# A one-layer conformer and mixture-of-experts block on one core: VectorE's order at a quarter's border, residuals through TensorE, identity products in TensorE's gaps

## The chip, the cores and the metric

The kernel runs on one core of a Trainium2 chip. The metric is the device time of one execution in microseconds, as the median of several runs; before the change it is 992.56 us over 3 runs (990.86 to 993.32). TensorE has two clock levels, 1.2 and 2.4 GHz; the profile calls the granted share 0.5 and 1.0.

## The reference, cut to what matters

1024 tokens of width 1024, one layer, so the context stream doesn't reach the output. All in float32:

```
mod = silu(c) @ w_ada + b_ada            # six rows: sh1, sc1, ga1, sh2, sc2, ga2
h = rmsnorm(x, g_mix_pre) * (1 + sc1) + sh1
a, gt = split(h @ w_in + b_in, 2)
u = depthwise_conv(a * sigmoid(gt), w_dw) + b_dw        # 31 taps along the tokens
y = silu(layernorm(u)) @ w_out + b_out
x = x + ga1 * rmsnorm(y, g_mix_post)
t = rmsnorm(x, g_ffn_pre) * (1 + sc2) + sh2
f = grouped_moe(t)                       # 16 experts in 4 groups, 2 experts per token
x = x + ga2 * rmsnorm(f, g_ffn_post)     # the output
```

## The kernel before, in words

The program is written engine by engine, each engine's instructions in the order of the code, with semaphores between them; no scheduler moves anything. A matrix product is split into three products of reduced-precision parts: an upper half ("hi", made by ScalarE) and a lower half ("lo", made by VectorE as the difference), so a projection's weights exist as `wi_hi` and `wi_lo`.

**Prologue.** VectorE sums the first two modulation rows over the rows of `w_ada` (L1196, L1199, `acc01`); TensorE starts with the bias of the two rows (L1755) and sums over partitions with a matrix of ones (L1760). VectorE and ScalarE take the result (L1202, L920) to gain and shift token tile 0; TensorE turns the tile (`turn_h`, L1774), ScalarE and VectorE split it in halves, and the projection begins.

**Quarters.** The 1024 channels go in four quarters q. In each, TensorE runs `project(q, i)` for 8 token tiles i: 24 products of 512 columns (L1791 to L1793). VectorE takes each out of PSUM with the bias (`evacuate`, L1280, three PSUM banks in turn), ScalarE makes the sigmoid, VectorE the product (`gate`, L1251). From quarter 1 on, TensorE also runs the convolution of the quarter before (`conv`, L1827) in two-group portions, with matrices that GpSimd builds from the taps (`make_m`, L704), after turning its input (`turn`, L1813). Quarter 0 also has the remaining tiles' gain (`gained`, L1221), shift on GpSimd (L695) and split (`h_lo`, L1227).

**Beside it** VectorE sums one further modulation row per quarter in 16 steps `weigh(q, n)` (L1269, L1272). Their weights come by `load_ada(q, n)` on SP into two buffers, so load n waits for weighing n - 2. When all 16 are done TensorE's `total(q, h)` (L1802) sums over partitions and VectorE's `summed_row` stores it. SP, one queue in the order of its code, also loads the next quarter's weights (after their `wi_lo`), biases and taps, and writes zeros to the result rows `f_rows` (`zero_f`, L496). At the border from q to q + 1, ScalarE makes the four parts of the next `wi_hi` (L908) and VectorE those of `wi_lo` (`split_lo`, L1209); part k is needed by the k-th pair of the next projection's steps.

**After the quarters** come the output projection with tokens' norms (L1884 to L1886, `turn_h2` L1894, router product `route` L1902), then the routing: a long chain on VectorE (L1494 and around) in which TensorE takes part twice, for prefix sums (L1930, L1933) and slots (L1941). Then the expert loop over supertiles of up to 256 rows: gate and up (L1977 to L1982), down (L2001 to L2003), scaled rows added to `f_rows` by indirect DMA. When all are added, SP reads `f_rows` back (L641, in loads of 1, 1, 2 and 4 tiles), ScalarE squares and sums (L1180), GpSimd makes the factor (L881, L883), VectorE scales (L1742) and adds the residual (L1745), and SP stores the tile (L645).

Of the kernel before, what the change touches and what calls it, by code (L numbers as in the profile page):

```python
# [20 lines left out]
P = 128  # L21
D = 1024
S = 1024
NT = S // P
# [24 lines left out]
CHUNKS = 6  # L49
RING = 4  # L50
KB = 1024
DG = D + NE
# [7 lines left out]
def dit_layer(nc, x, c, w_ada, b_ada, g_mix_pre, g_mix_post, g_ffn_pre, g_ffn_post,  # L60
# [3 lines left out]
    with ctx:  # L64
# [310 lines left out]
        fg_done = sem("fg_done")  # L375
        o_done = sem("o_done")
        stored = sem("stored")

# [24 lines left out]
        MODB = 7  # L403
        DN, TR = 4, 6
        PZ, PY, PH, PR = 0, 2, 4, 6

# [6 lines left out]
        def _(sp):  # L413
# [84 lines left out]
            for q in range(NQ):  # L498
# [6 lines left out]
                for n in range(2 * KT):  # L505
                    if q == 0 and n >= 8:
                        zero_f(n - 8)
                    if q == 0 and n == 2:
# [133 lines left out]
            out_t = out.rearrange("b (a i) d -> (b a) i d", i=NT)  # L642
            for i in range(NT):
                sp.wait_ge(o_done, i + 1)
                sp.dma_start(out_t[:, i, :], x1[:, i, :]).then_inc(stored, 16)  # L645
            sp.wait_ge(h2_stored[0], ONE_DMA + 16 * (NT // 2))
            sp.wait_ge(h2_stored[1], ONE_DMA + 16 * (NT // 2))
# [239 lines left out]
        def _(act):  # L887
# [285 lines left out]
            with act.Else():  # L1173
                y_0(0, w.c, last_st, last_st)

            for i in range(NT):
                act.wait_ge(fl[min(i, 2) if i < 4 else 3], 16)
                if i > 0:
                    act.wait_ge(sqf_done, i)
                act.activation(junk3[:, :], f_all[:, i, :], ACT.Square, scale=D ** -0.5,  # L1180
                               accum_out=sf[:, 0, i:i + 1]).then_inc(sqf_done, 1)


        @block.vector
        def _(dve):
# [128 lines left out]
            for i in range(NT):  # L1314
                if i + 3 < NT:
                    gained(i + 3)
                if i + 2 < NT:
                    h_lo(i + 2)
                evacuate(0, i)
                if i >= 1:  # L1320
                    gate(0, i - 1)
                    weigh(0, 2 * i - 2)
                    weigh(0, 2 * i - 1)
            for k in range(4):
                split_lo(1, k)
            gate(0, NT - 1)
            weigh(0, 2 * NT - 2)
            weigh(0, 2 * NT - 1)
            dve.wait_ge(f_zeroed, 16 * NT)
            for q in range(1, NQ):  # L1330
                p = q - 1
                for i in range(NT):
                    if i > 0:
                        weigh(q, 2 * i - 2)
                    if i > 1:
                        weigh(q, 2 * i - 1)
                    if i == NT - 1 and q < NQ - 1:
                        split_lo(q + 1, 0)
                        split_lo(q + 1, 1)
                    evacuate(q, i)  # L1340
                    if i < 2:
                        summed_row(p, i)
                    if i == 1:
                        weigh(q, 1)
                    if i == 6:
                        row_of(p)
# [393 lines left out]
            for i in range(NT):  # L1740
                dve.wait_ge(rf_done, i + 1)
                dve.scalar_tensor_tensor(out=f_all[:, i, :], in0=f_all[:, i, :], scalar=sf[:, 2, i:i + 1], in1=g3[:, :],  # L1742
                                         op0=ALU.mult, op1=ALU.mult).then_inc(fg_done, 1)
                dve.wait_ge(fg_done, i + 1)
                dve.tensor_tensor(x1[:, i, :], x1[:, i, :], f_all[:, i, :], ALU.add).then_inc(o_done, 1)  # L1745


        @block.tensor
        def _(pe):
# [3 lines left out]
            for sec in (1, 0):  # L1753
                for h in range(2):
                    pe.matmul(ps[:, 2 * sec + h, :], ones[0:1, :], mod_row[0:1, sec, 512 * h:512 * h + 512],  # L1755
                              start=True, stop=False)
            pe.wait_ge(acc1_done, KT)
            for sec in (1, 0):
# [3 lines left out]
                last.then_inc(ada1_mod, 1)  # L1762

            pe.wait_ge(mod1_done, 1)
            pe.wait_ge(shift_row, 1)
# [70 lines left out]
            for q in range(1, NQ):  # L1836
                for i in range(NT):
                    project(q, i)
                    if i < 2:
                        total(q - 1, i)  # L1840
                    if i == 0:
# [80 lines left out]
            with pe.Fori(0, NT // 2 - 1) as t:  # L1922
                step(2 * t + 1, 1, False, False)
                step(2 * t + 2, 0, False, False)
            step(NT - 1, 1, False, True)
            turn_h2(NT - 1, 1)
            route(NT - 1)

            pe.wait_ge(route_chain, marks["chosen"])
            pe.matmul(ps[:, PZ, 0:NE * (NT + 1)], tri[:, :], m9[:, :, :].rearrange("p t e -> p (t e)"),  # L1930
                      start=True, stop=False, skip_group_check=True)
            for t in range(NT):
                last = pe.matmul(ps[:, PZ, NE * (t + 1):NE * (NT + 1)], ones_r[:, :],  # L1933
                                 m9[:, t:t + 1, :].to_broadcast([P, NT - t, NE]),
                                 start=False, stop=(t == NT - 1), skip_group_check=True)
            last.then_inc(pos_done, 1)

            for j in range(2 * NT):
                if j % (NT // 2) == 0:
                    pe.wait_ge(route_chain, marks["slots", j // (NT // 2)])  # L1940
                last = pe.matmul(ps[:, PZ + 1, 0:2 * NSTC], oh_p[:, j, :], oh_t[:, j, :],  # L1941
                                 start=(j == 0), stop=(j == 2 * NT - 1))
            last.then_inc(slots_done, 1)


# [130 lines left out]
            with pe.If(st > NE):  # L2076
# [4 lines left out]
                pe.wait_ge(tables, 1)  # L2081
            w = Step(pe, last_st)
            pe.wait_ge(hetl_done, w.cn)
            with pe.If(w.h > 0):
                down_halves(3 * st, w.c)
                down_tiles(1, 3 * st, w.c + 1, (0, 1, 2, 3))
            with pe.Else():
                down_tiles(0, 3 * st, w.c, (0, 1, 2, 3))


# [32 lines left out]
```

## Time and profile before

| What | Value |
|---|---|
| median of 3 runs | 992.56 us (990.86 to 993.32) |
| the profiled execution's own time | 993.02 us |
| its span | 991.3 us |
| mean granted clock | 0.933 |
| PE busy | 829.3 us (84%) |
| PEld (weight loads) busy | 682.9 us (69%) |
| DVE busy | 575.2 us (58%) |
| POOL busy | 400.4 us (40%) |
| ACT busy | 393.0 us (40%) |
| chain that ended last | PE 61%, DMA 14%, DVE 10%, issue 5%, POOL 4% |

PE is TensorE, DVE VectorE, ACT ScalarE, POOL GpSimd and SP the queue engine. Busy shares are averages over stages: in the quarters TensorE works almost without a gap, in the prologue, the routing and at the end it waits. The granted clock before the first change on record, about 42 us, stands as 1.00 whatever it was; there the durations tell.

### The profile page before, as it was taken

The page shows a single profiled execution, that of the slowest core. Times are in us where ns is not written, and L with a number is a line of the kernel's source. Part 1 is how long each engine was busy: PE and PEld are TensorE (multiplying, and loading weights), DVE is VectorE, ACT ScalarE, POOL GpSimd, SP SyncE. Part 2 cuts the span into 40 slices and gives each one's busy share as a digit, 9 for nine tenths or more (in the row PEclk, how much of TensorE's full clock was granted, in tenths as well). Part 3 has the DMA queues.
Part 4 walks back from the last instruction along what each step waited for, and adds up shares of the span by engine and source line. Part 5 has one row for each costly group of instructions (what it writes and reads, how often), then busy time and mean ns, then how long its engine had stood idle before and what let it go on. Part 6 is the DMA issues. An engine that isn't in the chain of part 4 may idle for free.

```text
span 991.3 us, 14571 instructions
## 1 busy us (share of the span) xinstructions
PE 829.3 (84%) x4081; PEld 682.9 (69%) x4082; DVE 575.2 (58%) x679; ACT 393.0 (40%) x514; POOL 400.4 (40%) x355
## 2 busy tenths in 40 slices
PE   2399699999999799996348999999999999988830
PEld 1187488888788678885336787787787787766720
DVE  2767645657657744444765877565445445366707
ACT  1141201202102444452226877474544444456703
POOL 3055234344336413133024777453434244255526
PEclk9989799999999899998568999999999999999965
DMA  8645823423422511134827999977766576584347
GB/s 305 279 176 139 303 66 80 157 79 104 126 71 72 174 43 64 66 130 180 326 66 270 342 368 359 340 292 283 232 211 225 193 224 212 204 302 117 102 109 283
DMA packets 53081, 190.18 MB, mean 192 GB/s; under 512 B 18089, under 2 KB 18729, under 8 KB 37425
## 3 DMA queue, kind: packets, MB, share of 16 engines
q1 hardware_dynamic: 45602, 169.51, 47.6%
q0 software_dynamic: 6400, 20.11, 8.7%
q8 instruction: 21, 0.34, 0.1%
q10 hardware_dynamic: 1040, 0.07, 0.1%
q14 instruction: 18, 0.15, 0.0%
HBM read 168.60 MB, written 24.22 MB: 195 GB/s over the span
## 4 chain that ended last, share of the span: by engine, by line
PE 61%; DMA 14%; DVE 10%; issue 5%; POOL 4%; ACT 2%; SPq 2%; POOLq 1%; DVEq 0%; ACTq 0%
PE ps L1827 7%; DMA raw_gu<-in_w_up 6%; PE ps L1791 5%; PE ps L1793 5%; PE ps L1792 5%; PE ps L1884 3%; PE ps L2001 3%; PE ps L1886 3%; PE ps L1885 3%; PE ps L1977 3%; PE ps L2002 3%; PE ps L2003 3%; PE ps L1982 3%; PE ps L1981 3%; PE ps L1979 3%
## 5 line engine op out<-in xcount | busy, mean ns | idle before, releaser
L1068 ACT ACTIVATE pr_hi<-raw_gu 128x1024 fp32r (+1 forms) x128 | 132.2, 1057 | 85.1 <-PE ps L1982 51.9
L704 POOL TENSOR_TENSOR mx<-taps,eye 128x640 f32<-128x640 f32 x64 | 103.5, 1642 | 135.7 <-PE ps L1827 135.5
L1479 DVE TENSOR_TENSOR pr_lo<-raw_gu,pr_hi 128x1024 fp32r<-128x1024 f32 x96 | 115.6, 1245 | 60.1 <-ACT pr_hi L1068 58.5
L783 POOL TENSOR_TENSOR pr_lo<-raw_gu,pr_hi 128x1024 fp32r<-128x1024 f32 x32 | 82.8, 2587 | 114.2 <-ACT pr_hi L1068 107.5
L1791 PE MATMUL ps<-wi_hi,sp_hi 128*128 128x512 f32 x256 | 104.6, 409 | 11.0 <-DVE wi_lo L1209 8.6
L1476 DVE TENSOR_TENSOR pr_lo<-raw_d,pr_hi 128x1024 fp32r<-128x1024 f32 x48 | 71.2, 1516 | 59.9 <-ACT pr_hi L1062 59.9
L1793 PE MATMUL ps<-wi_hi,sp_lo 128*128 128x512 f32 x256 | 101.7, 397 | 0.0
L1792 PE MATMUL ps<-wi_lo,sp_hi 128*128 128x512 f32 x256 | 101.5, 396 | 0.0
L1062 ACT ACTIVATE pr_hi<-raw_d 128x1024 fp32r (+1 forms) x64 | 67.2, 1061 | 65.4 <-PE ps L1982 64.2
L1977 PE MATMUL ps<-pr_hi,xt_hi 128*128 128x512 f32 x176 | 72.0, 409 | 18.9 <-POOL pr_lo L783 10.3
L2001 PE MATMUL ps<-pr_hi,het_hi 128*128 128x512 f32 x176 | 73.2, 416 | 13.6 <-issue 5.3
L952 ACT ACTIVATE pre<-pre 128x256 f32<-128x256 f32 x32 | 13.3, 415 | 177.1 <-DVE pre L1280 177.1
L1272 DVE SCALAR_TENSOR_TENSOR acc<-ada_stage,silc,acc 128x512 f32<-128x512 f32 x56 | 71.1, 1302 | 12.1 <-DMA ada_stage<-in_w_ada 12.0
L1827 PEld LDWEIGHTS ps<-mx,ut 128*128 128x128 f32 x640 | 74.8, 192 | 4.1 <-issue 2.6
L1827 PE MATMUL ps<-mx,ut 128*128 128x128 f32 x640 | 75.8, 275 | 0.0
L780 POOL TENSOR_TENSOR pr_lo<-raw_d,pr_hi 128x1024 fp32r<-128x1024 f32 x16 | 38.7, 2416 | 82.4 <-ACT pr_hi L1062 82.4
L2002 PE MATMUL ps<-pr_lo,het_hi 128*128 128x512 f32 x176 | 70.4, 400 | 0.0
L2003 PE MATMUL ps<-pr_hi,het_lo 128*128 128x512 f32 x176 | 70.1, 398 | 0.0
L1982 PE MATMUL ps<-pr_hi,xt_lo 128*128 128x512 f32 x176 | 69.6, 396 | 0.0
L1981 PE MATMUL ps<-pr_hi,xt_lo 128*128 128x512 f32 x176 | 69.4, 394 | 0.0
L1979 PE MATMUL ps<-pr_lo,xt_hi 128*128 128x512 f32 x176 | 69.4, 394 | 0.0
L1980 PE MATMUL ps<-pr_lo,xt_hi 128*128 128x512 f32 x176 | 69.4, 394 | 0.0
(226 smaller groups left out, 1677.3 us busy)
## 6 DMA issues: line engine op xcount, KB each, us to landing
raw_d<-in_w_down SPq DMA_DIRECT2D x32, 1024.0 KB, 7.1
raw_gu<-in_w_gate SPq DMA_DIRECT2D x32, 1024.0 KB, 6.6
raw_gu<-in_w_up SPq DMA_DIRECT2D x32, 1024.0 KB, 7.0
ada_stage<-in_w_ada SPq DMA_DIRECT2D x64, 256.0 KB, 2.7
stage<-in_w_in SPq DMA_DIRECT2D x8, 1024.0 KB, 7.3
ada_first<-in_w_ada SPq DMA_DIRECT2D x3, 2048.0 KB, 15.3
xv<-in_x SPq DMA_DIRECT2D x4, 1024.0 KB, 16.1
f_rows<-zrow SPq DMA_DIRECT2D x8, 512.0 KB, 4.7
```

The source lines that it names most:

```text
L704: pool.tensor_tensor(mx[:, n % MSLOTS, :, :].rearrange("p d (i c) -> p d i c", i=NT), taps[:, q % 2, g, :].rearrange("p (d i) -> p d i", d ...
L1068: act.activation(pr_hi[:, slot_, :].rearrange("p (g n) -> p g n", g=2), raw_gu[:, bass.ds(q, 1), :, k, :].rearrange("p o g n -> p (o g) n" ...
L1479: dve.tensor_tensor(pr_lo[:, slot_, :].rearrange("p (g n) -> p g n", g=2), raw_gu[:, bass.ds(q, 1), :, k, :].rearrange("p o g n -> p (o g) ...
L1791: pe.matmul(o, sp_hi[:, k, tok], wi_hi[:, k, :], start=(k == 0), stop=False)
L1792: pe.matmul(o, sp_hi[:, k, tok], wi_lo[:, k, :], start=False, stop=False)
L1793: last = pe.matmul(o, sp_lo[:, k, tok], wi_hi[:, k, :], start=False, stop=(k == KT - 1))
L1827: last = pe.matmul(o, ut[:, b % 2, g, 2 * PAD - d:2 * PAD - d + P], mx[:, m % MSLOTS, d, :], start=(d == 0), stop=(d == ND - 1), skip_grou ...
L1977: pe.matmul(g, xh, pr_hi[:, sl, 0:F], start=first, stop=False)
L1982: return pe.matmul(up, xl, pr_hi[:, sl, F:], start=False, stop=end)
L2001: pe.matmul(o, het_hi[:, b, k, :], pr_hi[:, k, cols], start=(k == 0), stop=False)
L2002: pe.matmul(o, het_hi[:, b, k, :], pr_lo[:, k, cols], start=False, stop=False)
L2003: return pe.matmul(o, het_lo[:, b, k, :], pr_hi[:, k, cols], start=False, stop=(k == FT - 1))
```

## The change

Three groups of edits, and no other function is touched.

First, VectorE's order around the border from quarter 0 to quarter 1. Splits 0 and 1 of the next weights now stand ahead of the last tile's evacuation, with weighing 9 between them; weighings 10 to 15 stand behind all four splits and the last gate; `total(0, h)` and its `summed_row` move from behind tiles 0 and 1 of the next quarter to behind tiles 1 and 2, and that quarter's weighings are dealt out anew (two or three per tile from tile 2 on). SP starts the zero stores three loads earlier.

Second, at the end tiles 0, 2, 4 and 6 no longer get their residual on VectorE: TensorE adds `x1` (`residual`) and the scaled expert sum (`add_ffn`) in PSUM with an identity as moving or fixed operand, ScalarE copies the sum to `x1` (`summed_out`), and SP stores the tiles in turn.

Third, `spin(n)` issues n products of the identity with itself into an unused PSUM bank, at seven places of TensorE's order.

```
+W_LATE = 10
+        SUM_BANK = (0, 2, 6, 4)
...
-                    if q == 0 and n >= 8:
-                        zero_f(n - 8)
+                    if q == 0 and 5 <= n < 5 + NT:
+                        zero_f(n - 5)
...
-            for i in range(NT):
-                sp.wait_ge(o_done, i + 1)
+            for i in range(0, NT, 2):
+                sp.wait_ge(oa_done, i // 2 + 1)
                 sp.dma_start(out_t[:, i, :], x1[:, i, :]).then_inc(stored, 16)
+                sp.wait_ge(o_done, i // 2 + 1)
+                sp.dma_start(out_t[:, i + 1, :], x1[:, i + 1, :]).then_inc(stored, 16)
...
+            def summed_out(i):
+                b0 = SUM_BANK[i // 2]
+                act.wait_ge(turned_sum, i // 2 + 1)
+                act.activation(x1[:, i, :], ps[:, b0:b0 + 2, :].rearrange("p b n -> p (b n)"),
+                               ACT.Copy).then_inc(oa_done, 1)
...
                                accum_out=sf[:, 0, i:i + 1]).then_inc(sqf_done, 1)
+                if i >= 3 and i % 2 == 1:
+                    summed_out(i - 3)
+            summed_out(NT - 2)
...
+                if i == NT - 1:
+                    split_lo(1, 0)
+                    weigh(0, W_LATE - 1)
+                    split_lo(1, 1)
                 evacuate(0, i)
                 if i >= 1:
                     gate(0, i - 1)
-                    weigh(0, 2 * i - 2)
-                    weigh(0, 2 * i - 1)
-            for k in range(4):
-                split_lo(1, k)
+                    for n in (2 * i - 2, 2 * i - 1):
+                        if n < W_LATE - 1:
+                            weigh(0, n)
+            split_lo(1, 2)
+            split_lo(1, 3)
             gate(0, NT - 1)
-            weigh(0, 2 * NT - 2)
-            weigh(0, 2 * NT - 1)
-            dve.wait_ge(f_zeroed, 16 * NT)
+            for n in range(W_LATE, 2 * NT):
+                weigh(0, n)
+            def weighed_before(q, i):
+                if q == 1:
+                    return ((), (), (0,), (2, 3), (4, 5, 6), (7, 8, 9), (10, 11), (12, 13))[i]
+                return ((), (0,))[i] if i < 2 else (2 * i - 2, 2 * i - 1)
...
+                t0 = 1 if q == 1 else 0
...
-                    if i < 2:
-                        summed_row(p, i)
-                    if i == 1:
+                    if t0 <= i < t0 + 2:
+                        summed_row(p, i - t0)
+                    if i == t0 + 1:
                         weigh(q, 1)
+                    if q == 1 and i == 1:
+                        dve.wait_ge(f_zeroed, 16 * NT)
...
-                dve.wait_ge(fg_done, i + 1)
-                dve.tensor_tensor(x1[:, i, :], x1[:, i, :], f_all[:, i, :], ALU.add).then_inc(o_done, 1)
+                if i % 2 == 1:
+                    dve.wait_ge(fg_done, i + 1)
+                    dve.tensor_tensor(x1[:, i, :], x1[:, i, :], f_all[:, i, :], ALU.add).then_inc(o_done, 1)
...
+            def spin(n):
+                for _ in range(n):
+                    pe.matmul(ps[:, MODB, 0:P], ident[:, :], ident[:, :], start=True, stop=True)
+            spin(45)
             pe.wait_ge(acc1_done, KT)
...
                 last.then_inc(ada1_mod, 1)
+            spin(8)
             pe.wait_ge(mod1_done, 1)
...
-                    if i < 2:
-                        total(q - 1, i)
+                    t0 = 1 if q == 1 else 0
+                    if t0 <= i < t0 + 2:
+                        total(q - 1, i - t0)
...
             step(NT - 1, 1, False, True)
+            spin(30)
             turn_h2(NT - 1, 1)
+            spin(4)
             route(NT - 1)
+            spin(30)
             pe.wait_ge(route_chain, marks["chosen"])
...
             last.then_inc(pos_done, 1)
+            spin(30)
...
             last.then_inc(slots_done, 1)
+            spin(34)
...
             w = Step(pe, last_st)
+            def residual(j):
+                for h in range(2):
+                    pe.matmul(ps[:, SUM_BANK[j] + h, :], ident[:, :], x1[:, 2 * j, 512 * h:512 * h + 512],
+                              start=True, stop=False, skip_group_check=True)
+            def add_ffn(j):
+                pe.wait_ge(fg_done, 2 * j + 1)
+                for h in range(2):
+                    last = pe.matmul(ps[:, SUM_BANK[j] + h, :], ident[:, :], f_all[:, 2 * j, 512 * h:512 * h + 512],
+                                     start=False, stop=True, skip_group_check=True)
+                last.then_inc(turned_sum, 1)
+            pe.wait_ge(x1_done, NT)
+            residual(0)
+            residual(1)
             pe.wait_ge(hetl_done, w.cn)
...
                 down_tiles(0, 3 * st, w.c, (0, 1, 2, 3))
+            residual(2)
+            pe.wait_ge(y0_done, ONE + w.cn)
+            pe.wait_ge(y1_done, ONE + w.cn)
+            residual(3)
+            for j in range(NT // 2):
+                add_ffn(j)
```

TensorE in the prologue before, from the bias rows (L1755) over the sums (L1760) and tile 0's transposes (L1774) to the first projection:

```order
L1755 MATMUL ps<-mod_row,ones 128x512 x4
L1760 MATMUL ps<-acc_72,ones 128x512 x4
L1774 MATMUL ps<-ident,xv 128x128 x8
L1791 MATMUL ps<-wi_hi,sp_hi 128x512
L1792 MATMUL ps<-wi_lo,sp_hi 128x512
```

and the same place now (L1784 is the old L1755, L1795 the old L1760, L1810 the old L1774, L1789 is `spin`):

```order
L1784 MATMUL ps<-mod_row,ones 128x512 x4
L1789 MATMUL ps<-ident 128x128 x45
L1795 MATMUL ps<-acc_72,ones 128x512 x4
L1789 MATMUL ps<-ident 128x128 x8
L1810 MATMUL ps<-ident,xv 128x128 x8
L1827 MATMUL ps<-wi_hi,sp_hi 128x512
```

The identity products stand ahead of the sums, which wait for VectorE, and ahead of the transposes, which wait for tile 0.

VectorE at the border before, from the weighings of tile 6 on (`acc` is a weighing, `pre` an evacuation, `u` a gate, `wi_lo` a split, `total_row` a `summed_row`):

```order
L1272 SCALAR_TENSOR_TENSOR acc<-ada_stage,silc,acc 128x512 x2
L1280 TENSOR_TENSOR pre<-ps,bin_row 128x512
L1251 TENSOR_TENSOR u<-pre 128x16x16
L1272 SCALAR_TENSOR_TENSOR acc<-ada_stage,silc,acc 128x512 x2
L1209 TENSOR_TENSOR wi_lo<-stage,wi_hi 128x1024 x4
L1251 TENSOR_TENSOR u<-pre 128x16x16
L1272 SCALAR_TENSOR_TENSOR acc<-ada_stage,silc,acc 128x512 x2
L1280 TENSOR_TENSOR pre<-ps,bin_row 128x512
L1298 COPY total_row<-ps 1x512
```

and now, from the gate of tile 6's turn on (L1225 is the old L1209, L1288 the old L1272, L1296 the old L1280, L1267 the old L1251, L1314 the old L1298):

```order
L1267 TENSOR_TENSOR u<-pre 128x16x16
L1225 TENSOR_TENSOR wi_lo<-stage,wi_hi 128x1024
L1288 SCALAR_TENSOR_TENSOR acc<-ada_stage,silc,acc 128x512
L1225 TENSOR_TENSOR wi_lo<-stage,wi_hi 128x1024
L1296 TENSOR_TENSOR pre<-ps,bin_row 128x512
L1267 TENSOR_TENSOR u<-pre 128x16x16
L1225 TENSOR_TENSOR wi_lo<-stage,wi_hi 128x1024 x2
L1267 TENSOR_TENSOR u<-pre 128x16x16
L1288 SCALAR_TENSOR_TENSOR acc<-ada_stage,silc,acc 128x512 x6
L1296 TENSOR_TENSOR pre<-ps,bin_row 128x512 x2
L1314 COPY total_row<-ps 1x512
```

Before, four weighings stand between the gate of tile 5 and the first split; now none does, six stand behind the last gate, and the first summed row comes after two evacuations of quarter 1.

TensorE behind the expert loop now (L390 reads the last supertile's word, L2129 is `residual`, L2143 the wait for the last turned rows, L2144 the branch to the last down projection):

```order
L2118 UNCONDITIONAL_BRANCH
L390 ISA
L390 TENSOR_LOAD words
L390 ISA x2
L2129 MATMUL ps<-x_57,ident 128x512 x4
L2143 ISA
L2143 REGISTER_ALU
L2143 ISA
L2143 REGISTER_ALU
L2143 ISA
L2144 COMPARE_AND_BRANCH
```

Before, no matrix product stood between the word's load and the branch; now two residuals do, behind the loop's end.

## Rows read from the trace of the kernel before

**Rows 1.** TensorE's waits, 0 to 470 us, then 470 to 992: total, times, longest

```profile
PE ps L1760 <- DVE acc L1199: 12.6, 1, 12.6
PE ps L1791 <- DVE wi_lo L1209: 8.6, 1, 8.6
PE ps L1894 <- DVE h L1470: 8.4, 1, 8.4
...
PE ps L1956 <- issue: 9.2, 1, 9.2
PE ps L1941 <- DVE oh_p L1494: 8.2, 1, 8.2
PE ps L1930 <- DVE m L1494: 7.6, 1, 7.6
```

**Rows 2.** Timeline, 0 to 110 us: start, duration; and line L1760: ns min/median/max

```profile
16.76 7.16 PE L1755 MATMUL ps<-mod_row,ones 1*128 1x512 f32 x8 [16.76 <-DMA mod_row<-in_g_mix_pre]
...
26.75 9.72 DVE L1199 SCALAR_TENSOR_TENSOR acc<-ada_first,silc,acc 128x2048 f32<-128x2048 f32 x4 [0.16 <-DMA ada_first<-in_w_ada]
...
36.53 6.55 PE L1760 MATMUL ps<-acc,ones 128*128 128x512 f32 x8 [12.61 <-DVE acc L1199]
...
45.62 1.94 PE L1774 MATMUL ps<-ident,xv 128*128 128x128 f32 x8 [2.54 <-DVE xv L1234]
...
56.37 2.40 POOL L695 TENSOR_TENSOR xv<-xv,mod_row 128x1024 f32<-128x1024 f32 x1 [1.40 <-DVE xv L1221]
...
59.19 1.04 PE L1774 MATMUL ps<-ident,xv 128*128 128x128 f32 x8
...
L1760 PE MATMUL ps<-acc,ones x8: 593/1061/1223, 36.5 to 42.5; 128*128 128x512 f32 x8
```

**Rows 3.** The chain that ended last, in order of time: start, us

```profile
83.53 3.45 DMA ada_stage<-in_w_ada
...
106.79 4.01 DMA ada_stage<-in_w_ada
111.49 1.23 DVE wi_lo L1209
...
120.69 0.95 PE ps L1802 x2
...
128.14 0.95 PE ps L1802 x2
...
325.81 8.95 PE ps L1827 x80
```

**Rows 4.** Lines L1272 and L1209: ns min/median/max

```profile
L1272 DVE SCALAR_TENSOR_TENSOR acc<-ada_stage,silc,acc x56: 731/1383/1770, 76.1 to 312.0; 128x512 f32<-128x512 f32 x56
...
L1209 DVE TENSOR_TENSOR wi_lo<-stage,wi_hi x16: 1216/1222/2294, 46.6 to 245.5; 128x1024 fp32r<-128x1024 f32 x16
```

**Rows 5.** The same chain, output projection's end and routing

```profile
443.31 1.69 PE ps L1902 x16
...
467.36 1.99 PE ps L1894 x8
...
470.44 3.61 PE ps L1902 x16
```

**Rows 6.** Timeline of the routing: no bracket, no idle time before

```profile
484.37 0.17 DVE L1566 COPY cnt<-ps 128x16 f32<-128x16 f32 x1
...
495.73 0.21 DVE L1498 TENSOR_SCALAR dest<-ps 128x48 int32<-128x48 f32 x1
```

**Rows 7.** The end: branch L2076, timeline, chain, stores (count, KB, us to landing)

```profile
L2076 PEldq COMPARE_BRANCH  x1: 3746/3746/3746, 938.3 to 938.3; - x1
...
944.07 0.79 PE L2001 MATMUL ps<-pr_hi,het_hi 128*128 128x512 f32 x1 [4.82 <-issue]
...
986.98 1.22 DVE x L1745
...
out<-x SPq DMA_DIRECT2D x8, 512.0 KB, 2.6
```

More of the change, by code:

```diff
@@ L376, in dit_layer @@
         o_done = sem("o_done")
+        turned_sum = sem("turned_sum")
+        oa_done = sem("oa_done")
         stored = sem("stored")
@@ L1321, in _ @@
                     gate(0, i - 1)
-                    weigh(0, 2 * i - 2)
-                    weigh(0, 2 * i - 1)
-            for k in range(4):
-                split_lo(1, k)
-            gate(0, NT - 1)
-            weigh(0, 2 * NT - 2)
-            weigh(0, 2 * NT - 1)
-            dve.wait_ge(f_zeroed, 16 * NT)
+                    for n in (2 * i - 2, 2 * i - 1):
[3 more added lines that the diff above has]
+            split_lo(1, 3)
+            gate(0, NT - 1)
+            for n in range(W_LATE, 2 * NT):
[4 more added lines that the diff above has]
+                return ((), (0,))[i] if i < 2 else (2 * i - 2, 2 * i - 1)
             for q in range(1, NQ):
                 p = q - 1
+                t0 = 1 if q == 1 else 0
                 for i in range(NT):
[L1333 to L1336, printed above, removed]
+                    for n in weighed_before(q, i):
+                        weigh(q, n)
                     if i == NT - 1 and q < NQ - 1:
```

## The prediction

> **What bounds the kernel now.** I read TensorE's waits first [rows 1]. Outside the expert stage TensorE is the engine that the others feed, so every wait there moves the end unless something else then comes last. Three kinds stand out: 12.6 us before the first real product (L1760), 8.6 us at the border from quarter 0 to quarter 1 (L1791, for the lower half of the next weights, written by VectorE), and 8.4, 7.6, 8.2 and 9.2 us in the routing. Next come the instructions in order of time [rows 2], where the reader is to see which chain runs from the modulation to the first projection, and that TensorE works there at half speed: eight passes of L1760 take 6.55 us, 0.82 each, where the two passes of L1802 over equally many columns later take 0.95 together [rows 3]. The chain of waits [rows 3] gives the border, and again two transposes and routing products that run at half speed after a wait [rows 5]. Last I read the end [rows 7].
>
> All times are on the profiled execution: span 991.3, its own time 993.02, which is 0.46 above the median 992.56.
>
> **Prologue.** spin(45) is 45 float32 products of 128x128, two passes each. 80 such passes take 8.95 us at full speed, 0.112 each [rows 3], so 0.224 at half speed. They start when L1755 ends, 16.76 + 7.16 = 23.9 [rows 2]. The trace has no identity product of this kind; the nearest rows are those same passes and L1760, dense float32 work too. What TensorE spent at half speed before the clock rose: nearly all of L1760 (about 6 us; one of its passes, 593 ns, is fast [rows 2]) and, at the border, (120.69 - 112.86) less the 5.5 of a projection at full speed, lost at half rate, so 4.7 us [rows 3]. With 4.7 to 6 us at half speed the spins end at 23.9 + 90 x 0.112 + 2.35 to 3 = 36.3 to 37.0. VectorE's sums are ready at 26.75 + 9.72 = 36.5 [rows 2]: they fit, or cost 0.5. If they never raise the clock they end at 23.9 + 20.2 = 44.1 and cost 7.6; that is the other end.
> Then L1760 takes 3.5 instead of 6.55 (-3.1) and the first transposes 1.04 instead of 1.94 (-0.9) [rows 2]; spin(8) needs 1.8 and fits the 2.5 us between. Behind that VectorE is late by 0.2, since the split of the first weights stands ahead of the lower half of the first tile: -3.8. I count nothing for a first projection at full speed: the third tile's shift on GpSimd ends at 56.37 + 2.40 = 58.8, and its transposes already start at 59.19 [rows 2], so a faster first tile would wait there. Bounds: -4.4 to -3.0.
>
> **Border.** The work is re-ordered, nothing goes. In the clock of before: VectorE now does the first split when ScalarE's upper half is ready, about 103.5, while GpSimd builds its matrices; a split takes 1.22 alone and up to 2.29 beside GpSimd [rows 4], so it ends by 105.7. Then one weighing (0.73 to 1.77 [rows 4]), the second split at about 107.6, about 1 us of evacuation and gate, and splits three and four at 109.9 and 111.2. The zero stores, begun three loads earlier on SP, stand ahead of a weighing load just where the last tile's gain waits behind it (the load of 83.53 landed after 3.45, one beside zero stores after 4.01 [rows 3]; a whole store ahead may cost 1.4): I take 1.0, so the last projection of quarter 0 ends at 105.2 instead of 104.2, hidden behind the first split. The projection of the next quarter follows the splits and ends 1.4 after the fourth, at 112.6, at full speed, since no wait in it is long. Eight transposes (1.0) and the second projection (5.5) end at 119.1. What is late next is the sum L1802, moved behind this second projection: it waits for weighings 10 to 14, done after the gate at 111.6. Loads 12 and 14 are each issued when the weighing two before is done: 112.35 + 3.1 + 0.75 + 3.1 + 0.75 = 120.05 with a load of 3.1. The sum ends at 121.0; the same point in the work was 128.14 before [rows 3]: -7.1. With loads of 4.0 it is -5.3, with 2.6 and no extra delay -8.2. Later quarters keep 2 weighings per tile, at most 3, with one load awaited, under the 7.7 us of a tile; three PSUM banks let the evacuation be two tiles late.
>
> **Routing.** spin(30) takes 6.7 and spin(34) 7.6 us at full speed, in gaps of 8.4, 7.6, 8.2 and 9.2 [rows 1]; spin(4), 0.9, fits the copy of 1.0 that the route awaits. So the transposes L1894 take 1.0 instead of 1.99 and L1902 1.69 instead of 3.61 [rows 5]: -2.7 with 0.2 for what the copy leaves over. The position sums and slot products gain nothing: VectorE reads them at 484.37 and 495.73 straight after its own work [rows 6]. Nor do the experts' first products: about 4.6 us pass between the turned rows and them. Bounds: -4.1 (if the clock holds until there) to -1.0.
>
> **Last down projection.** Before it TensorE idles 4.82 us and then runs at half speed [rows 7]. residual(0) and residual(1), eight passes of 512 columns, 3.5 us at full and 6.8 at half speed, are put ahead of it. But the row of line 2076 is a branch of TensorE's own sequencer that took 3.75 us and ended at about 942.0; the residuals stand behind it and behind the register loads, so they start near 943.4 and cannot fill the gap. They then replace 0.7 us of waiting, delay the projection by 3.5 to 6.8, and give it full speed earlier. From 943.4: 3.5 + 5.5 plus half of the slow stretch (0 to 6 us) ends between 952.4 and 955.4, against 952.7. I take +1.2.
> The Trainium skill, "Runtime: NRT & Kernel Launch", section "Instruction fetch mechanics", says that a taken branch to a target outside the instructions at hand must fetch them first. By that rule the gap stays whatever is put behind the branch, +1.2 as taken; if the 4.82 us were a wait for VectorE instead, the residuals would fill it and the term would be about -3. The 3.75 us of the branch agrees with the rule.
>
> **Tail.** VectorE loses four additions of 1.23 [rows 7], 4.9 us, but every second tile now goes VectorE, TensorE (four passes, 1.7 at full and 3.4 at half speed), ScalarE copy 1.0, store. The last load of four tiles is not moved. I estimate tile 6 scaled at 983, summed at half speed by 986.4, copied by 987.5, and stores 6 and 7 issued together; before, the last was issued alone at 986.98 + 1.22 = 988.2 and such a store lands in 2.6 [rows 7]. Two together land about 1 later: -0.5 on balance. With full speed -2.3; if ScalarE's squares are held up behind its waits, +0.6.
>
> **Sum.** -3.8 - 7.1 - 2.7 + 1.2 - 0.5 = -12.9: 980.1 from 993.02, and 979.7 set to the median. The expert stage takes the shift as it stands: its loads restart only when its own products free buffers.
>
> **Rivals.**
> (1) The clock holds at places where I let it fall: experts' start -1.4, last projection -1.5 against my +1.2, additions -1.8: 975. For: a run's idle stretches fall differently. Against: TensorE idles 4 us or more at each.
> (2) The border's wait moves to the sum: loads of 4.0 or more and splits at 2.29 throughout: the border gives 3.5 instead of 7.1: 983.3. For: loads beside zero stores took 4.01. Against: the zero stores are past by then.
> (3) The spins do not raise the clock. Then the prologue costs 7.6 + 1.1, each of the four long spins takes 13.4 to 15.2 in gaps of 7.6 to 9.2, some 20 in all with the short one; -7.1 stays: 993.0 + 8.7 - 7.1 + 20 + 0.7 = 1015. It decides once the overshoot passes the 13 us that the rest gives, so only if the spins stay slow for good. Against: L1760, float32 too, has one pass of 593 ns among passes of 1061 [rows 2], so such work does raise the clock.
> (4) The gains are hidden, since the experts wait for weights anyway: 993. Against: before the experts start, transfers stand still.
>
> **How the numbers follow.** Forecast 0.61, its own range 976 to 984; (1) 0.15; (2) 0.15; (3) 0.05; (4) 0.04. The range of 8 in 10 takes in (1) and (2): 974.5 to 985.5. A difference below 0.3% (3 us) can't be told from none here. Faster 0.92, same 0.03, slower 0.05.
>
> **What would show it.** L1760's passes at 0.43 and the first projection near 46; TensorE's wait for the lower half below 2 us at the border, and a wait of about 1 at the sum; L1894 at 1.0 and L1902 at 1.7 in the routing, with no wait of VectorE for TensorE there; the residuals starting after the long branch; the last additions at 0.43 or 0.85 a pass. A border that still idles over 4 us, or a spin that is still running when its data are ready, would make the prediction wrong.

## The result, and the profile after

| What | Before | After |
|---|---|---|
| median of 20 runs | 992.89 us | 990.87 us (ratio 0.9978, interval 0.9967 to 0.9988) |
| profiled execution's own time | 993.02 us | 990.78 us |
| its span | 991.3 us | 989.1 us |
| mean granted clock | 0.933 | 0.960 |

The change gains 2.0 us where 12.9 were forecast; the time lies above the range. One of the 20 runs of the changed kernel took 4939 us; the ratio leaves it out, and without it the median is 990.78 us.

TensorE's waits of the changed kernel answer to [rows 1] (what waited, for whom: total, times, longest). L1863 is the old L1827, L1970 the old L1930, L1982 the old L1941:

```profile
PE ps L2136 <- DVE f_all L1770: 17.6, 4, 12.6
...
PE ps L1863 <- ACT ut L952: 4.3, 1, 4.3
...
PE ps L2129 <- issue: 3.3, 1, 3.3
...
PE ps L1982 <- DVE oh_p L1522: 2.3, 1, 2.3
PE ps L1931 <- DVE h L1498: 1.6, 1, 1.6
PE ps L1970 <- DVE m L1522: 0.8, 1, 0.8
...
PE ps L1827 <- DVE wi_lo L1225: 0.3, 1, 0.3
```

The 12.6 us of the prologue are gone, the 8.6 at the border are 0.3, the long waits of the routing are filled with identity products. L2136 costs nothing by itself: these are the sums at the end, waiting for the rows to come back. But there is one wait that the kernel before did not have: the convolution (L1863) waits 4.3 us for ScalarE's copy `ut` of its turned input. The chain that ended last shows what stands behind it (start, us, what):

```profile
107.73 1.34 DVE acc L1288 x2
109.09 2.71 DMA ada_stage<-in_w_ada
111.82 0.76 DVE acc L1288
112.60 0.33 SPq L470
112.97 6.26 DMA bin_row<-in_b_in
119.25 0.70 DVE pre L1296
119.98 0.42 ACT pre L958
120.39 0.49 ACT ut L952
120.93 4.13 PE ps L1863 x20
...
131.50 2.43 PE ps L1863 x20
```

Read it upwards from L1863. ScalarE can't copy the turned tile until it has done the sigmoid of quarter 1's first tile, which stands ahead of it in ScalarE's order. The sigmoid waits for VectorE's evacuation L1296, and that for quarter 1's bias row. SP loads the bias behind all weighing loads of quarter 0, and the last of these waits for a weighing (111.82) that the change has put behind the four splits and the gate. So the bias is issued at 112.97, takes 6.26 us beside two 1 MB weight loads, and when the convolution may start at last its 20 products take 4.13 instead of 2.43 us: the granted clock is 0.5 from 121.3 to 124.7.

The stages by TensorE's first and last products, in us; before is the mean of three traces, after of two, with their extremes:

| Stage | Before | After | Difference | Forecast |
|---|---|---|---|---|
| start to first projection | 49.7 (49.4 to 49.9) | 46.1 (45.9 to 46.2) | -3.6 | -3.8 |
| quarter 0 | 54.1 (53.8 to 54.3) | 56.9 (56.8 to 57.0) | +2.9 | together -7.1 |
| border, to the second convolution portion's end | 35.1 (35.0 to 35.3) | 31.5 (30.7 to 32.3) | -3.6 | |
| rest of the quarters | 198.9 | 198.9 | 0 | 0 |
| output projection | 119.2 (119.0 to 119.4) | 119.9 (119.1 to 120.6) | +0.7 | 0 |
| routing, to the first expert's products | 53.1 | 50.6 | -2.5 | -2.7 |
| experts | 429.7 (428.9 to 430.4) | 431.5 (431.1 to 432.0) | +1.8 | 0 |
| last down projection | 13.0 (12.7 to 13.4) | 14.2 (14.1 to 14.3) | +1.2 | +1.2 |
| tail | 38.6 | 39.0 | +0.4 | -0.5 |

The sum of the differences is -2.7. Of the 10.2 us that are missing, 6.3 are missing at quarter 0 and the border, 1.8 in the experts, and the rest in small pieces elsewhere.

### The profile page after: what moved, and what is told of

Same layout as the page of the kernel before. It is cut to its first block, busy times and chain, and to the rows that moved or that the text cites. A ratio compares the mean times of both kernels' runs of the same rounds, so it can differ in the third digit from the quotient of the medians.

```text
span 989.1 us, 15361 instructions
## 1 busy us (share of the span) xinstructions
PE 889.0 (90%) x4475; PEld 731.1 (74%) x4476; DVE 568.6 (57%) x675; ACT 397.2 (40%) x518; POOL 396.1 (40%) x355
## 4 chain that ended last, share of the span: by engine, by line
PE 64%; DVE 7%; issue 5%; POOL 5%; ACT 3%; DMA 3%; POOLq 1%; DVEq 0%; ACTq 0%; SPq 0%
PE ps L1863 7%; PE ps L1827 4%; PE ps L1828 4%; PE ps L1829 4%; PE ps L2019 4%; PE ps L2020 3%; PE ps L2021 3%; PE ps L2022 3%; PE ps L2024 3%; PE ps L2043 3%; PE ps L2023 3%; PE ps L2045 3%; PE ps L2044 3%; PE ps L1921 3%; PE ps L1923 3%
## 5 line engine op out<-in xcount | busy, mean ns | idle before, releaser
L1827 PE MATMUL ps<-wi_hi,sp_hi 128*128 128x512 f32 x256 | 104.1, 407 | 2.7 <-DVE sp_lo L1243 2.4
L2019 PE MATMUL ps<-pr_hi,xt_hi 128*128 128x512 f32 x176 | 72.7, 413 | 19.6 <-POOL pr_lo L789 10.1
L1863 PEld LDWEIGHTS ps<-mx,ut 128*128 128x128 f32 x640 | 76.3, 195 | 9.2 <-ACT ut L952 5.2
L1863 PE MATMUL ps<-mx,ut 128*128 128x128 f32 x640 | 77.5, 279 | 4.3 <-ACT ut L952 4.3
L2043 PE MATMUL ps<-pr_hi,het_hi 128*128 128x512 f32 x176 | 72.2, 410 | 8.9 <-POOL pr_lo L786 5.6
L1288 DVE SCALAR_TENSOR_TENSOR acc<-ada_stage,silc,acc 128x512 f32<-128x512 f32 x56 | 68.2, 1247 | 16.2 <-DMA ada_stage<-in_w_ada 16.2
L2020 PE MATMUL ps<-pr_hi,xt_hi 128*128 128x512 f32 x176 | 70.3, 399 | 0.0
```

Source lines behind the costliest of these rows:

```text
L1827: pe.matmul(o, sp_hi[:, k, tok], wi_hi[:, k, :], start=(k == 0), stop=False)
L1863: last = pe.matmul(o, ut[:, b % 2, g, 2 * PAD - d:2 * PAD - d + P], mx[:, m % MSLOTS, d, :], start=(d == 0), stop=(d == ND - 1), skip_grou ...
L2019: pe.matmul(g, xh, pr_hi[:, sl, 0:F], start=first, stop=False)
L2020: pe.matmul(up, xh, pr_hi[:, sl, F:], start=first, stop=False)
L2043: pe.matmul(o, het_hi[:, b, k, :], pr_hi[:, k, cols], start=(k == 0), stop=False)
```

## The experiments

Each edit stands against the changed kernel unless it says otherwise, and each time against runs of the kernel before on the same chip in the same session (992.5, 993.2 and 992.9 us in the three sessions). Where two changed kernels are compared, the difference by the ratios counts more than that of the medians, since they often ran on different chips.

### The bias row earlier

```
-                if q < NQ - 1:
+                    if q == 0 and n == 12:
+                        load_bin(1)
+                    load_ada(q, n)
+                if 0 < q < NQ - 1:
                     load_bin(q + 1)
```

> The changed kernel, but SP loads the second quarter's bias row ahead of load 12 of the weighings, not behind load 15. Theory A (the border's gain is lost to the bias row: it is issued at 112.97, behind loads that wait for VectorE's weighings, lands about 119.2, and the first evacuation of quarter 1, ScalarE's sigmoid and copy of the turned tile, and the convolution stand behind it): the bias is issued near 105 and has landed when weighing 15 ends, so the evacuation goes at 116.4 instead of 119.25, the convolution at 118 instead of 120.9, and its first 20 products take 2.5 instead of 4.1 since the clock doesn't fall: 4.4 less, 986.5 us. Rival B (the copy of the turned tile or the weighings set the convolution in any case): under 1 us less at that place, 990. Rival C (the border's gain comes, but the experts' weight loads take it back): 4.4 less at the border and 990.5 in all.

Measured: 984.48 us, ratio 0.9923 (0.9902 to 0.9945), against 0.9978 for the changed kernel. SP, VectorE and ScalarE at the border (start, us, engine; in the bracket the idle time before; L954 copies the turned tiles, L960 is the sigmoid):

```profile
104.50 0.33 SPq L455 DMA_DIRECT2D bin_row<-in_b_in  x1
...
115.68 1.28 DVE L1298 TENSOR_TENSOR pre<-ps,bin_row 128x512 f32<-128x512 f32 x2
...
116.40 0.42 ACT L960 ACTIVATE pre<-pre 128x256 f32<-128x256 f32 x1 [11.48 <-DVE pre L1298]
116.73 1.06 ACT L954 ACTIVATE ut<-ps 128x512 f32<-128x512 f32 x2
```

The bias is issued 8.5 us earlier, VectorE evacuates as soon as its last weighing is done, and TensorE's wait for `ut` falls from 4.3 to 1.1 us, with no half speed behind it. The border takes 27.2 us instead of 31.5, 4.3 less where 4.4 were expected. The whole gains 6.4 us by the medians and 5.5 by the ratios; in its trace 1.4 us of that stand in quarter 0 (55.5 us, 56.9 in the changed kernel), where the clock did not fall. Theory A holds; rivals B and C fall, since the gain is at the border and reaches the end.

### The first evacuation ahead of the last weighings

With the bias early, and:

```
-            for n in range(W_LATE, 2 * NT):
+            for n in range(W_LATE, 12):
                 weigh(0, n)
+            evacuate(1, 0)
+            for n in range(12, 2 * NT):
+                weigh(0, n)
...
-                    evacuate(q, i)
+                    if q > 1 or i > 0:
+                        evacuate(q, i)
```

> e1_bias_early, and VectorE takes the first tile of quarter 1 out of PSUM behind weighing 11, not behind weighing 15. Theory A (with the bias early the border is down to what TensorE needs: in e1 the convolution begins 2.1 us after the second projection of quarter 1, of which the sum takes 0.9): the evacuation goes near 109, the convolution begins at the sum's end, 1 us earlier than in e1, 983.5 us. Rival (something else, the sum's last weighing, is as late as the evacuation): no change, 984.5.

Measured: 983.27 us, ratio 0.9884 (0.9866 to 0.9902). VectorE's row:

```profile
109.20 0.69 DVE L1298 TENSOR_TENSOR pre<-ps,bin_row 128x512 f32<-128x512 f32 x1 [0.37 <-DMA bin_row<-in_b_in]
```

The evacuation goes at 109.20, TensorE's wait for `ut` is gone, and the border takes 26.0 us, 1.1 less than in the run before, as theory A had it. In the time the size of the step is not settled: it is 1.2 us by the medians and 3.9 by the ratios, whose intervals just touch. From the first projection to the end of the border it is 81.4 us, against 89.1 before: -7.8 where -7.1 was forecast for what the change alone gave only -0.8.

### The border as before

VectorE's order, the place of the sums and the zero stores as in the kernel before; identity products and tail as changed.

```
-                if i == NT - 1:
-                    split_lo(1, 0)
-                    weigh(0, W_LATE - 1)
-                    split_lo(1, 1)
...
+            for k in range(4):
+                split_lo(1, k)
             gate(0, NT - 1)
```

> The changed kernel with VectorE's border, the sums' place and the zero stores as before; the identity products and the tail as changed. Theory A (after the lost wait the reordering is still worth something): TensorE stands again about 8 us at the border, and convolution and all behind it come 2 to 3 us later than in the changed kernel: 993.5 us. Rival (the reordering is worth nothing or costs, since the wait only moved from the weights to the convolution's input): 990.5 us or less. Rival D (the earlier zero stores are what delays the last tile of quarter 0): the wait of the last transposes for GpSimd goes back from 2.4 to about 1 us here.

Measured: 989.82 us, ratio 0.9978 (0.9967 to 0.9990), the same as the changed kernel. TensorE's waits at the projection and the transposes (here L1819 is the first projection product, L1802 the transposes):

```profile
PE ps L1819 <- DVE wi_lo L1225: 8.8, 1, 8.8
PE ps L1802 <- POOL xv L701: 2.5, 2, 1.5
```

The old wait of 8.8 us is back and the kernel is no slower: the rival holds, the reordering as it stands is worth nothing. It moved the wait from the weights to the convolution's input and paid for it in quarter 0, which takes 54.0 us here and 56.9 in the changed kernel. Rival D fits too: of the two waits for GpSimd the longer, 1.5, is an earlier tile's, and that of the last tile is back to 1.0 us.

### The zero stores as before

On the best kernel of these (bias early, first evacuation early, tail of before):

```
-                    if q == 0 and 5 <= n < 5 + NT:
-                        zero_f(n - 5)
+                    if q == 0 and n >= 8:
+                        zero_f(n - 8)
```

> e6_evac_old_tail with the zero stores where they stood before (from load 8 on, not from load 5). In all kernels with the changed border TensorE's lead shrinks from 4.0 us to 2.6 at the transposes of tile 7, and with the old border it does not. Theory D (the zero stores ahead of the weighing loads delay VectorE and with it the gain of tile 7): the wait of these transposes for GpSimd goes from 2.3 to about 1 us, and 1.3 us less in all, 978.8 us. Rival (what delays that tile is VectorE's new order, or the later stores delay loads 12 to 15 instead): 980.1 or more.

Measured: 982.18 us, ratio 0.9890 (0.9874 to 0.9907), not faster than with the stores moved (980.07 us, ratio 0.9863, shown below). TensorE's waits, 50 to 140 us (L1808 are the transposes of quarter 0, L1836 the sum):

```profile
PE ps L1808 <- POOL xv L699: 1.6, 2, 1.0
...
PE ps L1836 <- DVE acc L1283: 1.4, 1, 1.4
```

Both halves of the expectation are right at once. The wait at tile 7 falls from 2.3 to 1.0, and quarter 0 takes 54.1 instead of 55.4 us; so the earlier stores do delay that tile by 1.3 us. But now they stand ahead of the last weighing loads, one of which lands after 4.06 us, and the sum waits 1.4 for its weighing: the border takes 27.4 instead of 26.0. Where the stores stand gains nothing, it only picks who waits.

### Without the prologue's products, without the routing's

```
-            spin(45)
...
-            spin(8)
```

> The changed kernel without the 45 and the 8 identity products of the prologue. Theory A (most of the prologue's 3.7 us is lost again before the border, where TensorE's lead shrinks from 4.0 us at tile 1 to 1.0 us at tile 7's products, because VectorE's weighings, which wait for loads, don't move with it): the first projection comes 3.7 us later, the border 1.0 later, 991.9 us. Rival (the prologue's gain arrives whole at the end): 994.5 us.

Measured: 993.44 us, ratio 1.0018 (1.0001 to 1.0035): 2.6 us over the changed kernel by the medians and 4.0 by the ratios. Theory A expected 1.0 and falls; the measure fits the rival, by which the 3.7 us arrive at the end. Its one trace doesn't serve for the 3.7 us: there the sums took 5.15 us, not 6.55 as in [rows 2], so the clock rose earlier by itself, and the first projection started at 47.3. In ten other traces, all with the products, it starts at 45.9 to 46.4, in three of the kernel before at 49.4 to 49.9.

```
-            spin(30)
             turn_h2(NT - 1, 1)
-            spin(4)
             route(NT - 1)
...
-            spin(30)
...
-            spin(30)
...
-            spin(34)
```

> The changed kernel without the 30, 4, 30, 30 and 34 identity products of the routing. Theory A (they are worth the 2.5 us by which the lead grows from the output projection's end to the first expert's products): 993.3 us, the transposes ahead of the last router product at half speed again, and the expert stage takes 425.5 us as in the other runs. Rival (the products ahead of the experts cost later what they give: of the 422.4 us that the expert stage took in the kernel before, all runs with them take 425.5): the expert stage is back at 422.4 here, 990.9 us, no change.

Measured: 993.69 us, ratio 0.9998 (0.9985 to 1.0010): 2.8 us over the changed kernel by the medians, 2.0 by the ratios. The transposes and the last router product in the routing without these products:

```profile
463.14 1.97 PE L1931 MATMUL ps<-ident,h 128*128 128x128 f32 x8 [8.40 <-DVE h L1498]
466.22 3.59 PE L1939 MATMUL ps<-rwt,h2t 128*128 128x16 f32 x16 [1.11 <-ACT h2t L1022]
```

and with them, in the changed kernel:

```profile
463.52 1.16 PE L1931 MATMUL ps<-ident,h 128*128 128x128 f32 x8 [1.62 <-DVE h L1498]
...
465.80 1.96 PE L1939 MATMUL ps<-rwt,h2t 128*128 128x16 f32 x16 [0.22 <-ACT h2t L1022]
```

1.97 and 3.59 become 1.16 and 1.96, and the stage takes 50.6 to 50.7 instead of 53.1 us in every trace with these products. Theory A holds. The rival falls: the experts take 431.8 us without these products too.

### The tail as before, and the first residuals later

All residuals on VectorE again, none on TensorE:

```
-                if i % 2 == 1:
-                    dve.wait_ge(fg_done, i + 1)
...
+                dve.wait_ge(fg_done, i + 1)
...
-            residual(0)
-            residual(1)
...
-            for j in range(NT // 2):
-                add_ffn(j)
```

> The changed kernel with the tail as before: all residuals on VectorE, none on TensorE. Theory A (the two traces differ by +0.7 from the last turned rows to the end of the last down projection, and by +0.3 from the loads of f to the end, so the edit costs): 989.9 us, last down projection at half speed again, 13.4 us from the last turned rows to its end instead of 14.1. Rival (the residuals on TensorE gain at the end, by 0.5 as predicted or more): 991.4 us or more.

Measured: 987.89 us, ratio 0.9958 (0.9941 to 0.9974): 3.0 less than the changed kernel by the medians, some 2 by the ratios. Theory A holds in its direction, the edit costs; from the last turned rows to the end of the last down projection it is 11.9 us, where 13.4 were expected.

```
-            residual(0)
-            residual(1)
             pe.wait_ge(hetl_done, w.cn)
...
+            residual(0)
+            residual(1)
             residual(2)
```

> The changed kernel with residuals 0 and 1 behind the last down projection, where TensorE idles some 16 us. Theory A (the residuals in front delay that projection by their 5 us at half speed and give back half of it through the clock): from the last turned rows to the projection's end 12.5 to 13.4 us instead of 14.0, 989.5 us. Rival (they cost nothing, since they raise the clock for the projection): 991 us or more.

Measured: 988.62 us, ratio 0.9949 (0.9934 to 0.9964): 2.3 us less than the changed kernel by the medians, 2.9 by the ratios. TensorE behind the expert loop in this kernel (L2043 is the first down product, L2129 the residuals):

```profile
940.27 0.79 PE L2043 MATMUL ps<-pr_hi,het_hi 128*128 128x512 f32 x1 [4.46 <-issue]
...
948.49 7.03 PE L2129 MATMUL ps<-x,ident 128*128 128x512 f32 x16
```

and in the changed kernel:

```profile
939.30 5.39 PE L2129 MATMUL ps<-x,ident 128*128 128x512 f32 x8 [3.27 <-issue]
944.13 0.80 PE L2043 MATMUL ps<-pr_hi,het_hi 128*128 128x512 f32 x1
...
950.00 3.59 PE L2129 MATMUL ps<-x,ident 128*128 128x512 f32 x8
```

Behind the projection the 16 passes cost nothing, since TensorE then waits 9.4 us for the returned rows anyway. Ahead of it 8 of them run mostly at half speed, 5.39 us, and what they give back (the projection takes 6.0 us, 8.6 before) is less. So theory A holds: from the last turned rows to the projection's end it is 12.8 us here. In all traces together it is 14.0 to 14.5 us in seven traces with the residuals ahead, and 11.9 to 13.4 in seven without. The new tail itself takes 37.6 to 40.5 us, the old one 38.5 to 39.4: no gain to be seen, and more spread.

### All together

Bias early, first evacuation early, tail of before, all identity products.

> e5_evac_early with the tail of before (no residual on TensorE). If the gains add up (e1 took 6.4 from the changed kernel, the old tail 3.0), 980.5 us. Rival (the old tail's gain in e3 lay in when the clock fell, not in the work): the same time as e5, 983.5 to 984.5.

Measured: 980.07 us, ratio 0.9863 (0.9845 to 0.9880). The gains add up to what was expected, 980.5; against the run with the tail as changed it is 3.2 us less by the medians and 2.1 by the ratios, so the rival, no change, falls. This is the fastest kernel of the study. That it lands within half a microsecond of the 979.7 predicted for another kernel is partly chance: it lacks the tail's edit and carries the experts' loss.

### Two more traces of the kernel before, one more of the changed

> The kernel before once more, for its trace. From the first expert's products to the last turned rows its trace has 428.6 us, every changed kernel with those tables 430.9 to 432.1. Theory E (that stretch differs by when the clock falls in it, and the one trace of before is a short one): 430 to 432 us here. Rival (the changed kernels really are slower there): 428.6 us again.

> The kernel before a third time, for the same question: theory E 430 to 432 us from the first expert's products to the last turned rows, its rival 428.6 us.

> The changed kernel once more, for its trace. Theory E: the same stretch is between 428.6 and 432 us; its rival 431.7 us again. At the border the bias row is issued near 113 and awaited to about 119.2 as before, and the convolution starts near 121, in either case.

From the first expert's products to the last turned rows: 428.9, 430.4 and 430.0 us in the kernel before, 432.0 and 431.1 in the changed one, 431.1 to 432.3 in the nine others. So neither answer holds whole: the first trace of before was a short one, but every changed kernel is still longer than all three, by 1.8 us on the mean. At the border the second trace of the changed kernel shows what the first did: the bias row is issued at 112.59 and takes 6.45 us, and the convolution starts at 120.73. Views of the expert window, the first of before, the second of before, the changed one (us, busy time of PE, PEld, DVE, ACT and POOL, granted clock, DMA share, GB/s):

```profile
510.38:939.26 428.88, 400.48 (x1816) 326.70 (x1816) 248.33 (x246) 249.24 (x273) 209.15 (x167) 0.98 0.73 250
```

```profile
509.97:940.35 430.38, 400.82 (x1816) 326.70 (x1816) 248.28 (x246) 249.08 (x273) 209.85 (x167) 0.98 0.73 249
```

```profile
504.06:936.03 431.97, 403.27 (x1816) 328.73 (x1816) 247.85 (x246) 249.21 (x273) 208.83 (x168) 0.97 0.73 248
```

With the same 1816 products TensorE is busy 2.4 to 2.8 us longer, and what is left of the window is 28.4 and 29.6 us before, 28.7 after: it does not wait more, it works more of the time at the lower clock. The granted clock stands at 0.5 for 16.5 to 16.9 us of this window in the three traces of before, and for 19.2 to 23.8 us in the eleven of changed kernels. The other changed kernels are busy 401.8 to 403.7 us. Why the clock is lower there stays open. It is not the routing's identity products, without which TensorE is busy 403.2 us, and none of the runs that leave out one group of the edits brings the old figure back.

## Why the prediction was wrong, step by step

**Prologue** (-3.8): right. L1795, the old L1760, has no wait left and takes 3.68 us:

```profile
23.84 12.83 PE L1789 MATMUL ps<-ident 128*128 128x128 f32 x90
26.72 9.72 DVE L1215 SCALAR_TENSOR_TENSOR acc<-ada_first,silc,acc 128x2048 f32<-128x2048 f32 x4 [0.16 <-DMA ada_first<-in_w_ada]
36.51 3.68 PE L1795 MATMUL ps<-acc,ones 128*128 128x512 f32 x8
```

The products end at 23.84 + 12.83 = 36.67, beside VectorE's 26.72 + 9.72 = 36.44, so they fit as worked out [rows 2], and the first projection starts 3.6 us earlier.

**Border** (-7.1): this step failed. The splits went as forecast: TensorE's wait for the lower half is 0.3 us, and the second projection of quarter 1 is 12.5 us ahead of its place before. What failed is the sentence "What is late next is the sum L1802". The sum was in time, TensorE did not wait at it; late was the bias row. The prediction named a border that still idles over 4 us as a sign of its being wrong, and the 4.3 us are that. The working followed TensorE's and VectorE's order and named SP's queue only for the zero stores and the weighing loads. It did not ask what else stands on SP behind the weighing loads that now wait longer. In the kernel before the same bias load was issued at 111.97, 1.0 us earlier, and nobody waited for it (timeline of SP and VectorE before):

```profile
111.97 0.50 SPq L451 DMA_DIRECT2D bin_row<-in_b_in  x1
...
120.90 0.69 DVE L1280 TENSOR_TENSOR pre<-ps,bin_row 128x512 f32<-128x512 f32 x1 [3.12 <-PE ps L1793]
```

The evacuation there waited for TensorE, 8.9 us after the bias was issued; the bias had landed after 5.7 us. Once TensorE was 11 us earlier, that cover was gone. The remark that three PSUM banks let the evacuation be two tiles late was true of PSUM and beside the point: the evacuation releases the sigmoid, and behind the sigmoid on ScalarE stands the copy that the convolution needs. With the bias moved the forecast comes true: quarter 0 and border together take 6.5 us less with that alone and 7.8 less with the evacuation too, both inside the bounds of -8.2 to -5.3.

The Trainium skill, "DMA: Bandwidth & Descriptors", section "Rules for kernel authors", advises to issue a transfer early and to wait for it late. By that rule the place in SP's order, and not the 6.26 us of the transfer, is what to mend, and the first experiment agrees: it moves the issue by 8.5 us and the wait for the bias is gone.

**Quarter 0** (+1.0, thought hidden): the size was nearly right, 1.3 us by the zero stores, but nothing hid it, since the splits no longer end last. Another 1.5 come from the clock. The transposes of tile 7 (L1810) wait 2.4 us for GpSimd, and the projection's products behind them take 0.63 us where they took 0.39:

```profile
86.82 0.39 PE L1829 MATMUL ps<-wi_hi,sp_lo 128*128 128x512 f32 x1
89.56 1.16 PE L1810 MATMUL ps<-ident,xv 128*128 128x128 f32 x8 [2.36 <-POOL xv L701]
...
90.95 0.63 PE L1828 MATMUL ps<-wi_lo,sp_hi 128*128 128x512 f32 x1
```

In the changed kernel's two traces and in two of the experiments the granted clock is 0.5 for 3.4 us at that wait, and quarter 0 takes 56.6 to 57.0 us. In five traces of the experiments with a wait of the same size the clock stays up, and it takes 55.1 to 55.5.

**Routing** (-2.7): right, -2.5; VectorE's chain reads the position sums and the slots as late as before.

**Last down projection** (+1.2): right, +1.2. TensorE's branch took 3.36 us, and the residuals started behind it, as told; they did not fill the gap.

**Tail** (-0.5): +0.4, within the bounds of -2.3 to +0.6. The parts came near what was worked out (the last sum takes 3.0 us where 3.4 were worked out, its copy 1.0):

```profile
980.61 2.99 PE ps L2136 x4
983.62 1.02 ACT x L1186
```

**Experts and output projection** (0): "The expert stage takes the shift as it stands" was wrong by 1.8 us, and the output projection took 0.7 more on the mean, from one of two traces, by the clock as well: the granted clock is 0.5 for 10.2 us there in that trace and for 6.8 in the other, as before.

**The rivals.** None of them was what happened. The second had the border's wait move, but to the sum, and at a price of 3.6 us; it moved to the convolution's input and cost 6.3. The fourth (gains hidden behind the experts' loads) gave the time nearest to the one measured, for a wrong reason: the gain of the bias row reached the end undiminished. The terms of the first rival add up to 974, not 975; nothing hangs on it.

## What to carry to other kernels

When an edit removes a long wait, list everything that the waiting hid, on every queue: for each instruction that is moved back, look for the loads that wait for it and then for what is queued behind those loads. Of a step that comes earlier, follow each thing that it needs back to its issue, also the small ones that no row of the profile names because they were never awaited. And work that fills an idle gap belongs behind the work on the path, unless the gap is shown to end only after it.

## What the runs showed of the hardware

The bias row, 256 KB, took 6.26 and 6.45 us from issue to landing in the two traces of the changed kernel, where two 1 MB loads were issued half a microsecond later, and 4.6 (104.59 to 109.20, as VectorE waited for it) in the run with the evacuation ahead, where a weighing load and a zero store were issued within 2 us ahead of it.

After a wait of 2.0 to 2.4 us in quarter 0 the granted clock fell to half in four traces, and after one of 2.1 to 2.5 us at the same place it did not in five others. Kernels that are alike up to that place therefore differ by 1.5 us there, and stage lengths should be read from several traces.

Identity products of 128x128 in float32 raise the clock: in the prologue their passes start 0.21 us apart up to 29.1 us and 0.11 apart from there on, 12.83 us for 90 passes; in the routing 60 passes took 6.94 us, all at the higher level. The sums behind the prologue's products took 3.68 us, where they had taken 6.55.
